# Hybrid S5 and latent-attention layer on one core: a batch of scheduling edits, four low parts per head turn moved to GpSimd among them

**Trace summary.** How to read it: one execution, slowest core, us unless ns; L and a number is a source line. 1 busy time by engine, 2 the same in 40 slices (tenths; PEclk the granted TensorE clock), 3 DMA queues, 4 the chain that set the end, 5 groups by cost and what they waited for, 6 DMA issues and landing times.

```text
span 1361.6 us, 25662 instructions
## 1 busy us (share of the span) xinstructions
PE 1352.0 (99%) x9644; PEld 1220.2 (90%) x9644; DVE 890.5 (65%) x1320; ACT 650.5 (48%) x910; POOL 23.0 (2%) x50
## 2 busy tenths in 40 slices
PE   9999999999999999999999999999999999999998
PEld 8999999999999998878888888888888888888897
DVE  6687868587785666568666666666666655545545
ACT  5566556474556444355444444444444453334332
POOL 0022000000001000000000000000000000000000
PEclk9999999999999999999999999999999999999999
DMA  8656544444465776653656665566666666656563
GB/s 287 195 191 182 169 140 157 147 149 162 136 193 164 246 230 200 229 188 124 197 177 200 186 197 185 186 191 193 186 191 192 200 233 189 191 175 200 171 203 107
DMA packets 79773, 253.19 MB, mean 186 GB/s; under 512 B 16544, under 2 KB 17504, under 8 KB 79584
## 3 DMA queue, kind: packets, MB, share of 16 engines
q1 hardware_dynamic: 78304, 251.69, 58.9%
q0 software_dynamic: 1408, 0.63, 0.2%
HBM read 248.08 MB, written 2.10 MB: 184 GB/s over the span
## 4 chain that ended last, share of the span: by engine, by line
PE 98%; DVE 1%; ACT 1%; DMA 0%; issue 0%; SPq 0%; DVEq 0%
PE ps L889 23%; PE ps L892 12%; PE ps L878 11%; PE ps L879 10%; PE ps L880 10%; PE ps L901 9%; PE ps L903 9%; PE ps L902 9%; PE ps L1089 1%; PE ps L1090 1%; PE ps L1108 1%; DMA xrow<-x 0%; PE ps L1026 0%; PE ps L1067 0%; PE ps L1040 0%; PE ps L1048 0%
## 5 line engine op out<-in xcount | busy, mean ns | idle before, releaser
L463 DVE TENSOR_TENSOR wlo<-raw,whi 128x1024 fp32r<-128x1024 f32 x450 | 546.6, 1223 | 287.2 <-ACT whi L507 286.1
L507 ACT ACTIVATE whi<-raw 128x1024 fp32r<-128x1024 f32 x450 | 474.9, 1057 | 399.4 <-PE ps L903 184.8
L889 PE MATMUL ps<-hT,whi 128*128 128x512 f32 x1376 | 477.1, 390 | 0.0
L892 PE MATMUL ps<-hT,wlo 128*128 128x256 f32 x1376 | 388.2, 282 | 0.0
L889 PEld LDWEIGHTS ps<-hT,whi 128*128 128x128 f32 x1376 | 258.4, 188 | 53.8
L892 PEld LDWEIGHTS ps<-hT,wlo 128*128 128x128 f32 x1376 | 260.4, 189 | 0.0
L878 PE MATMUL ps<-xT,whi 128*128 128x256 f32 x784 | 225.5, 288 | 0.5 <-DVE wlo L463 0.5
L879 PE MATMUL ps<-xT,whi 128*128 128x256 f32 x784 | 219.4, 280 | 0.0
L880 PE MATMUL ps<-xT,wlo 128*128 128x256 f32 x784 | 218.6, 279 | 0.0
L878 PEld LDWEIGHTS ps<-xT,whi 128*128 128x128 f32 x784 | 147.4, 188 | 2.0 <-issue 1.1
L879 PEld LDWEIGHTS ps<-xT,whi 128*128 128x128 f32 x784 | 147.6, 188 | 0.4
(11 more groups left out here) (271 smaller groups left out, 1428.1 us busy)
## 6 DMA issues: line engine op xcount, KB each, us to landing
raw<-slabs SPq DMA_DIRECT2D x450, 512.0 KB, 3.6
xrow<-x SPq DMA_DIRECT2D x4, 512.0 KB, 6.7
rows<-x SPq DMA_DIRECT2D x4, 512.0 KB, 6.5
gb<-ln_rows SPq DMA_DIRECT2D x4, 512.0 KB, 7.7
eraw<-slabs SPq DMA_DIRECT2D x4, 512.0 KB, 5.4
gb<-ln_rows SPq DMA_DIRECT2D x1, 2048.0 KB, 8.3
out<-rows SPq DMA_DIRECT2D x8, 256.0 KB, 2.4
yb<-u SPq DMA_DIRECT2D x32, 24.0 KB, 3.2
```

Source lines behind the costliest of these rows:

```text
L463: unit.tensor_tensor(wlo[:, s, :], raw[:, s, :], whi[:, s, :].bitcast(F32), ALU.subtract).then_inc(done, 1 + empty_after)
L507: nc.scalar.activation(whi[:, s, :], raw[:, s, :], ACT.Copy).then_inc(hi_ready, 1 + empty + first)
L889: mm(ps[:, bank, :], hi, src[:, kt].rearrange("p a t -> p (a t)"), start=(first and n == 0), stop=False)
L892: ins = mm(ps[:, bank, TOK:512], lo, src[:, kt, 0, :], start=False, stop=done)
```

**Starting point.**

- median of 3 runs: 1363.94 us (1363.84 to 1363.95)
- profiled execution: 1363.84 us, span 1361.6 us
- TensorE matmul (PE): 1352.0 us busy, 99% of the span
- VectorE (DVE): 890.5 us, 65%
- ScalarE (ACT): 650.5 us, 48%
- GpSimd (POOL): 23.0 us, 2%
- chain that ended last: PE 98%, DVE 1%, ACT 1%
- granted TensorE clock: 1.00
- one low part, 128x1024, on DVE: 1223 ns, 450 of them
- one high part, 128x1024, on ACT: 1057 ns, 450 of them

**Computes.**

```python
z = h @ w_in                       # 256 tokens x 2048, IN_WIDTH = 6208 columns
u_ssm, c_q, c_kv, k_rope_raw, gate_logits = jnp.split(z, split_at, axis=-1)
y_ssm = s5_scan(u_ssm, ...)        # 64 groups of 16 channels, 64 complex states each
glu_a, glu_b = jnp.split(jax.nn.gelu(y_ssm) @ w_glu, 2, axis=-1)
ssm_out = glu_a * jax.nn.sigmoid(glu_b)
q = rms_norm(c_q, q_norm_g) @ w_uq         # 16 heads x (128 + 64 rotary)
kv = rms_norm(c_kv, kv_norm_g) @ w_ukv     # 16 heads x (128 + 128)
mla_out = mla_attention(q_nope, rope(q_rope), k_nope, rope(k_rope_raw), v)
g_ssm, g_mla = jnp.split(jax.nn.sigmoid(gate_logits), 2, axis=-1)
h = layer_norm(ALPHA * h + (g_ssm * ssm_out + g_mla * mla_out) @ w_out)
ffn = (jax.nn.silu(h @ w_ffn_gate) * (h @ w_ffn_up)) @ w_ffn_down
h = layer_norm(ALPHA * h + ffn)
```

**Patch.**

- VectorE's low parts of head slabs 10, 13, 16 and 19 are done by GpSimd, with a semaphore of their own; GpSimd's second half of the `u` spread is split around its first two low parts.
- The last tile of the front goes to bank 0 in place of a bank of its own, so its copy counts in `tile_free[0]` and `last_u` is gone; `FREE0` becomes (9, 8).
- ScalarE's head turns 0 to 2 become a loop, with one small copy at the start of a turn; within a turn the high part of slab 8 comes after the two `trig` steps, and each `tanh_gate` comes after the next high part (and exponential).
- VectorE's front low parts 20, 22, 23, 27 and 28 come later among the RMS-norm and rotary steps.
- TensorE's front turn 1 is in the loop.

```diff
--- before.py
+++ after.py
@@ -85,12 +85,13 @@
 ACT = mybir.ActivationFunctionType
 
 
-DVE_HEAD = tuple(k for k in range(HEAD_PER) if k != HEAD_HOLE)
-N_DVE = len(DVE_HEAD)
+POOL_HEAD = (10, 13, 16, 19)
+DVE_HEAD = tuple(k for k in range(HEAD_PER) if k != HEAD_HOLE and k not in POOL_HEAD)
+N_DVE, N_POOL = len(DVE_HEAD), len(POOL_HEAD)
 LO_HEAD = HEAD0
 LO_GLU = LO_HEAD + HG * N_DVE
 HEAD_TILES = 8
-FREE0 = (8, 8)
+FREE0 = (9, 8)
 
 GATHER_SP = 20
 U_AT, Y_AT = (4, 6, 7, 8, 9), tuple(range(12, 23))
@@ -225,7 +226,7 @@
         tvals = cst[:, C_T:C_T + TOK]
 
         raw_ready = [sem(f"raw_ready{s}") for s in range(RING)]
-        hi_ready, lo_dve, slab_used = sem("hi_ready"), sem("lo_dve"), sem("slab_used")
+        hi_ready, lo_dve, lo_pool, slab_used = sem("hi_ready"), sem("lo_dve"), sem("lo_pool"), sem("slab_used")
         early_ready = [sem(f"early_ready{n}") for n in range(EARLY)]
         early_hi, early_lo, early_used = sem("early_hi"), sem("early_lo"), sem("early_used")
         h_shift, normed_act = sem("h_shift"), sem("normed_act")
@@ -246,7 +247,6 @@
             sem(n) for n in ("phase_ready", "trig_ready", "bu_psum", "rotated", "states_ready"))
         base_zero, u_zero, k_zero, in_u, in_d, in_y = (sem(n) for n in (
             "base_zero", "u_zero", "k_zero", "in_u", "in_d", "in_y"))
-        last_u = sem("last_u")
         in_u_po, in_y_po = [sem(f"in_u_po{n}") for n in range(2)], sem("in_y_po")
         b_base, c_base, b_powers, c_powers, wt_psum, wb_ready, k_psum, k_ready, y_psum, y_ready = (sem(n) for n in (
             "b_base", "c_base", "b_powers", "c_powers", "wt_psum", "wb_ready", "k_psum", "k_ready", "y_psum", "y_ready"))
@@ -356,7 +356,6 @@
                     sy.wait_ge(u_zero, 1)
                     for e in range(2):
                         sy.wait_ge(tile_free[e], FREE0[e])
-                    sy.wait_ge(last_u, 1)
                 for p in range(3 * n, 3 * n + 3 if n < 4 else 16):
                     spread_piece(sy, p // 4, p % 4, 0, in_u)
 
@@ -380,6 +379,8 @@
                     before = k - RING - (RING if k - RING == HEAD_HOLE else 0)
                     if before < 0:
                         done, count = lo_dve, i * N_DVE + (LO_HEAD + before + 1)
+                    elif before in POOL_HEAD:
+                        done, count = lo_pool, i * N_POOL + (POOL_HEAD.index(before) + 1)
                     else:
                         done, count = lo_dve, i * N_DVE + (LO_HEAD + DVE_HEAD.index(before) + 1)
                     if k == HEAD_HOLE:
@@ -470,15 +471,23 @@
 
             po.wait_ge(u_zero, 1)
             for e in range(2):
-                po.wait_ge(tile_free[e], 7 - e)
+                po.wait_ge(tile_free[e], FREE0[e] - 2)
             for p in range(16):
                 spread_piece(po, p // 4, p % 4, 1, in_u_po[0], 0, UT // 2)
             for e in range(2):
                 po.wait_ge(tile_free[e], FREE0[e])
-            po.wait_ge(last_u, 1)
-
-            for p in range(16):
-                spread_piece(po, p // 4, p % 4, 1, in_u_po[1], UT // 2, UT)
+
+            def spread_rest(p0, p1):
+                for p in range(p0, p1):
+                    spread_piece(po, p // 4, p % 4, 1, in_u_po[1], UT // 2, UT)
+            spread_rest(0, 8)
+            for i in range(HG):
+                for k in POOL_HEAD:
+                    low_part(po, nc.gpsimd, i * HEAD_PER + HEAD0 + k, k % RING, lo_pool)
+                    if i == 0 and k == POOL_HEAD[0]:
+                        spread_rest(8, 12)
+                    if i == 0 and k == POOL_HEAD[1]:
+                        spread_rest(12, 16)
 
             po.wait_ge(bu_psum, HG)
             po.wait_ge(y_ready, HG + 1)
@@ -530,8 +539,7 @@
                 e = (m + 1) % 2
                 ac.wait_ge(slab_used, FRONT0 + 2 * m + 20)
                 nc.scalar.activation(ustage[:, m, :, :].rearrange("p j k -> p k j"),
-                                     ps[:, e if m < UT - 1 else YP, 0:TOK].rearrange("p (k j) -> p k j", j=STEP), ACT.Copy
-                                     ).then_inc(tile_free[e] if m < UT - 1 else last_u, 1)
+                                     ps[:, e, 0:TOK].rearrange("p (k j) -> p k j", j=STEP), ACT.Copy).then_inc(tile_free[e], 1)
 
             high(0, FRONT0, FRONT_PER, RING)
             high(0, FRONT0, FRONT_PER, RING + 1)
@@ -695,6 +703,7 @@
                             ac.wait_ge(slab_used, i * HEAD_PER + HEAD0 + 8)
                         nc.scalar.activation(vT[:, t, :], ps[:, TP + t, :], ACT.Copy).then_inc(v_ready, 1)
 
+                nc.scalar.activation(start[:, 7:8], cst[:, C_ONES:C_ONES + 1], ACT.Copy)
                 latent(0, qT, 0)
                 latent(0, qT, 1)
                 hp(4)
@@ -710,19 +719,19 @@
                 latent(2, kT, 3)
                 hp(7)
                 kernel_out()
-                hp(8)
                 trig(i, 0)
                 trig(i, 1)
+                hp(8)
                 hp(9)
                 values_out()
                 hp(10)
                 hp(11)
                 for n in range(16):
-                    if n % 2 == 1:
-                        tanh_gate(n // 2)
                     hp(12 + n)
                     if n % 3 == 0 and n < 12:
                         exps(n // 3)
+                    if n % 2 == 1:
+                        tanh_gate(n // 2)
                     if n % 3 == 2 and n < 12:
                         copy_pt(n // 3)
                     if last and n == 11:
@@ -730,8 +739,9 @@
                     if last and n in (11, 12, 13):
                         y_high(2 * (n - 11))
                         y_high(2 * (n - 11) + 1)
-            for i in range(HG):
-                head_turn(i, i == HG - 1)
+            with ac.Fori(0, HG - 1) as i:
+                head_turn(i)
+            head_turn(HG - 1, last=True)
 
 
             gelu(UT - 2, UT)
@@ -860,7 +870,10 @@
 
             def head_low(i, k):
 
-                pe.wait_ge(lo_dve, i * N_DVE + (LO_HEAD + DVE_HEAD.index(k) + 1))
+                if k in POOL_HEAD:
+                    pe.wait_ge(lo_pool, i * N_POOL + (POOL_HEAD.index(k) + 1))
+                else:
+                    pe.wait_ge(lo_dve, i * N_DVE + (LO_HEAD + DVE_HEAD.index(k) + 1))
 
             def late_low(v):
 
@@ -921,10 +934,10 @@
                 if t == 1:
                     ins.then_inc(xt_psum, 1)
 
-            def front_half(i, e, h, bank=None):
+            def front_half(i, e, h):
                 v = FRONT0 + 2 * e + h
                 pe.wait_ge(lo_dve, i * 4 + (v + 1))
-                fold_tile(e if bank is None else bank, v % RING, 0, xT, range(8 * h, 8 * h + 8), h == 0, h == 1).then_inc(slab_used, 1)
+                fold_tile(e, v % RING, 0, xT, range(8 * h, 8 * h + 8), h == 0, h == 1).then_inc(slab_used, 1)
 
             def front_turn(i):
                 for e in range(2):
@@ -960,8 +973,7 @@
                 fold_tile(e, e, 0, xT, range(8, 16), False, True).then_inc(slab_used, 1)
 
             pe.wait_ge(in_cst, 16)
-            front_turn(1)
-            with pe.Fori(2, 6) as i:
+            with pe.Fori(1, 6) as i:
                 front_turn(i)
 
             for n in range(2):
@@ -971,9 +983,9 @@
             with pe.Fori(6, FRONT_TURNS - 1) as i:
                 front_turn(i)
 
-            pe.wait_ge(xt_lo, 8)
-            for h in range(2):
-                front_half(FRONT_TURNS - 1, 0, h, YP)
+            pe.wait_ge(tile_free[0], FRONT_TURNS - 1)
+            front_half(FRONT_TURNS - 1, 0, 0)
+            front_half(FRONT_TURNS - 1, 0, 1)
 
 
             for i in range(HG):
@@ -1013,8 +1025,6 @@
                     pe.wait_ge(c_powers, i * 2 + 2)
                     if i:
                         pe.wait_ge(max_ready, i * 4)
-                    else:
-                        pe.wait_ge(last_u, 1)
                     for m in range(PT // 2):
                         for first, cols_, n_cols in ((0, 0, GROUP), (1, GROUP, 3 * GROUP)):
                             for c in range(2):
@@ -1451,7 +1461,6 @@
             for r in (0, 32):
                 st(V.tensor_copy(turn[r:r + 32, 1, :], ps[32 - r:64 - r, 0, 0:TOK]))
             V.tensor_tensor(turn[0:ROPE, 0, :], ps[0:ROPE, 0, 0:TOK], cosr[0:ROPE], ALU.mult).then_inc(tile_free[0], 1)
-            front_low(20)
             st.wait()
             ve.wait_ge(tile_free[0], FRONT_PER + 1)
             st(V.tensor_tensor(turn[0:ROPE, 1, :], turn[0:ROPE, 1, :], sinr[0:ROPE], ALU.mult)); st.wait()
@@ -1460,15 +1469,18 @@
                     st(V.tensor_tensor(zT[64 * n + r:64 * n + r + 32, 8 + n, :], turn[r:r + 32, 0, :],
                                        turn[r:r + 32, 1, :], op))
                 st(V.memset(zT[64 * (1 - n):64 * (1 - n) + 64, 8 + n, :], 0.0))
+            front_low(20)
             front_low(21)
             for n in range(2):
 
                 ve.wait_ge(sq_ready, CT * n + CT)
```

(17 more changed lines are left out.)

**Effect.** Change in run time: +0.76%.

| | before | changed |
|---|---|---|
| median | 1363.89 us (1363.62 to 1363.95) | 1374.7 us (1373.23 to 1378.88) |
| profiled execution | 1363.84 us, span 1361.6 us | 1373.19 us, span 1371.4 us |
| ratio | | 1.0076 (1.0056 to 1.0096) |

The account below looks back on a forecast made before the run. The prediction took TensorE, busy 99% of the span, as the bound. Its terms, 1.8 + 0.75 + 0.9 + 1.3 + 0.3 - 0.2, made about 4.8 us more: 1368.7 us, range 1365.4 to 1373.5 us.

Parts of the forecast that it names:

- TensorE bounds, so work taken from VectorE gains nothing: Whole kernel: TensorE is busy 99% of the span, so moving 16 low parts to GpSimd returns at most 0.5 us.
- GpSimd: its subtract has 3.3 us and fits, 0.3 us for misses: Head slab 10: about 3.3 us from high part to use, GpSimd's subtract expected to fit; 0.3 us given for misses.
- the warning sign of a subtract over 3.5 us: GpSimd's low parts: a subtract slower than 3.5 us would carry the time to 1373 us and beyond.
- The high part of slab 8 behind the trig steps comes 0.45 us late in each turn: Head slab 8: low part ends at 215.2, TensorE wants it at 214.71; 0.45 us a turn, 1.8 us in four.
- Bank 0 must be copied out before the first head turn, 0.75 us: Head entry: bank 0 copied out (0.63 us) before the first latent tile; 0.75 us with the hand-overs.
- At the edge of the turns the late tanh costs 0.3 us, three times: Between head turns: last gate's tanh comes behind a 1.06 us high part, freeing its bank late; 0.9 us in all.
- a second step that I named only as a risk: ScalarE's head loop: a costly loop edge would carry the time to 1373 us and beyond; not in the sum.
- In the front, low part 22 comes 1.3 us late: Front: low part 22 waits for all eight squares and both sums; estimated 1.3 us late.
- 0.2 us taken off the sum: Last term of the sum, minus 0.2 us, with no reason given beside it.

**Why the prediction was wrong.**

The forecast was slower, 1368.7 us with 1373.5 us as the upper end; the kernel took 1374.7 us. The main cause is the low parts given to GpSimd: priced at 0.3 us, they cost 4.7 us, because GpSimd's subtract stops VectorE instructions, among them the one on which TensorE waits next. The kernel gained nothing and lost 10.8 us, by three groups of edits. Undoing them one after the other gives 4.7 us for GpSimd's four low parts a turn (1370.02 us without them), 3.0 us for ScalarE's loop and order (1366.99 us with neither), and 3.4 us for the front and its last bank (the kernel before took 1363.55 us in those runs). No group alone is the whole slowdown; the largest, and the one that was mis-sized by far, is GpSimd's, and 4.5 of its 4.7 us go when slab 13 alone goes back to VectorE (1370.21 us). These sizes hold for this order of undoing. Put into the kernel before one at a time, the groups cost 10.1, 5.3 and 3.4 us, 18.8 in all: some of the waits lie under one another, and with the other groups in place the scaling told of below began ahead of GpSimd in three of the four traced turns.

- **TensorE bounds, so work taken from VectorE gains nothing.** Right. TensorE had waited 0.5 us in total for low parts before, and no run with fewer low parts on VectorE was faster.
- **GpSimd: its subtract has 3.3 us and fits, 0.3 us for misses.** This step failed. The subtract did fit: it takes 2.4 us (3.4 at most, so the warning sign of a subtract over 3.5 us did not come), and TensorE never waited for one. But I asked only whether GpSimd's own result comes in time, and not what its work does to VectorE. VectorE so lost more than it had given away: 901.1 us busy in place of 890.5. In the profiled execution all of that is off TensorE's path but one instruction, the scaling of the probabilities, on which TensorE's transposes wait at once: 2.0 us. With GpSimd's part alone in the kernel before, this happened in all four turns and cost 10.1 us; with slab 13 taken out of that, 1.5 us. Slab 10 has a hand in the collision: its subtract, and low part 11 in the place of low part 10, hold VectorE up, so that the scaling begins about 0.6 us later against the transposes than with all low parts on VectorE, and comes to lie at the start of slab 13's subtract. Whether the collision goes with slab 10 alone back on VectorE was not run.
  The Trainium skill, "SBUF — State Buffer", section "Who interferes with whom", has it so: a VectorE instruction in a 2-port mode, or one with two SBUF inputs while the GpSimd instruction reads SBUF, contends with GpSimd for a shared port pair. "Whoever issues first gets the shared pair for the whole instruction; the other fully blocks". The traces agree, the order of issue too: the same scaling was stretched when it began 0.06 us behind GpSimd (turn 0) and spared when it began 0.20 us ahead (turn 1). That the scaling, with one tensor input, was in a 2-port mode is not shown.
- **The high part of slab 8 behind the trig steps comes 0.45 us late in each turn.** Right: 0.41 us, four times.
- **Bank 0 must be copied out before the first head turn, 0.75 us.** Right in kind, short in size: 1.04 us, as the copy (0.63 us) and both hand-overs stand bare between the two tiles.
- **At the edge of the turns the late tanh costs 0.3 us, three times.** Right: 0.27 us each. But the loop brought a second step that I named only as a risk: ScalarE's loop has a table load of 1.28 us and a small copy at the head of each pass, ahead of the copy that frees bank 0, 0.44 us at the edges of turns 1 and 2. Turn 3, outside the loop, has none.
- **In the front, low part 22 comes 1.3 us late.** Too much for the place and too little for the front: 0.58 us there, but 0.42 and 0.78 us at low parts 20 and 28, which the prediction put at nothing without a reason; with all three 1.8 us.
- **0.2 us taken off the sum.** The prediction gives no reason beside it but the 0.5 us of waits for low parts that might come back. None came back: with GpSimd's part alone these waits were 0.6 us, and in the changed kernel 2.1.

With the measured sizes the trace gives 1.8 + 1.0 + 1.6 + 0.8 + 0.9 = 6.1 us without GpSimd, where the sum had 4.75 us, and 6.5 us were measured. So GpSimd's 4.7 us in place of 0.3 is 4.4 of the 6.0 us between forecast and result. By itself it would have left the time near 1373.1 us, just inside the range; the rest, about 1.6 us of other steps that were sized too low or left out, took it beyond 1373.5.

Not settled: the profiled execution shows one collision, of 2.0 us, and lies at 1373.19 us; others took up to 1378.88 us. So of GpSimd's 4.7 us only 2.0 are seen in a trace; that the rest is more of the same is argued from its going with slab 13. Two things that the traces show would make such a scatter: whether the scaling is hit is decided by 0.06 to 0.32 us in each turn, and after such a wait TensorE's clock may fall to its lower level (1.5 us lost once, with GpSimd's part alone). For the clock the record has a sign: the three longest of the nine executions (1374.85, 1375.42 and 1378.88 us) have a mean granted clock of 0.998, the other six 0.999 or 1.000. How many collisions the longest had was not traced. The kernels without slab 13 on GpSimd scatter by 1.2 to 2.5 us, so part of the scatter has another source. The kernel with the front's edits alone ranges over 3.5 us, and in its longest execution, 1369.49 us, the time from the first to the last instruction is 1364.2 us, well within the others' 1363.8 to 1365.9: there the excess lies outside that span.

**What to carry to other kernels.**

An idle engine isn't free to use: ask what its work does to the other engines' instructions, and if those stand still, whether one of them is the link between two stages of the engine that bounds. Here 16 subtracts lifted off VectorE made VectorE busier, and one 0.34 us instruction among many carried all of the cost that the trace shows. When the bounding engine is 99% busy, each edit to the order of the others is priced at the place where its next instruction waits, to tenths of a microsecond, and a loop's head belongs to that list.

**What the hardware showed that was not expected.**

- A GpSimd subtract of 128x1024 floats takes 2.4 us, and up to 3.4 us when VectorE's own subtract began just ahead of it (GpSimd at 391.39 us, VectorE at 391.34 us, which then kept its 1.22 us). VectorE's `TENSOR_TENSOR_SCAN` of 128x64, 0.27 us alone, took 2.4 us when it began 0.14 us behind GpSimd's subtract.
- One bare wait of TensorE of 2.0 us was followed by about 3.4 us at the lower clock, although TensorE was busy again within that time; in the other three turns the same wait left the granted clock at 1.00. In the changed kernel the 1.8 us wait left it at 1.00 too.
- ScalarE's code of the unrolled turns has no table load at a turn's start; rolled into a loop it has one of 1.28 us in each pass, the first included (0.9 us of TensorE's time there, with ScalarE's part alone).
